# Applying the second norm per token, behind the row turns

## Chip, core and metric

The kernel runs on one core of a Trainium2 chip. The metric is the device time of one execution in microseconds; less is better. All arithmetic is float32 except a few small tables. The core has a matrix engine (TensorE, PE in the profile), a vector engine (VectorE, DVE), a scalar engine (ScalarE, ACT), GpSimd (POOL) and SyncE (SP), which issues most DMAs. PE writes into eight PSUM banks, the other engines copy results out of them.

## The reference, cut to what matters

Two transformer layers are computed on 512 tokens of width 1024. The first ends in a mixture of experts. What the change touches is the norm ahead of it, its router, and the rows that the experts receive:

```
x = x + gate1 * mixed                       # mixed = [y_rwkv, y_sb] @ w_out
h2 = rms_norm(x, norm2_g) * (1.0 + scale2) + shift2
logits = h2 @ router_w + router_b           # 32 experts
top_logit, top_idx = lax.top_k(logits, 4)
top_gate = jax.nn.softmax(top_logit, axis=-1)
# every token's row of h2 goes to its 4 experts:
# act = swiglu(row @ w1[e] + b1[e]);  y = (act @ w2[e] + b2[e]) * gate
x = x + gate2 * (sum of a token's 4 y)
```

rms_norm divides by the root of the mean square of a token's 1024 values plus 1e-6. With std that root, and g = (1 + scale2) * norm2_g, a token's row is `x * g / std + shift2`, which is also `(x * g + std * shift2) / std`; its logits are `(x * g) @ router_w / std + shift2 @ router_w + router_b`.

## The kernel before

Activations lie transposed: `xT` and `hT` are eight tiles (`KD` = 8) of 128 features by 512 tokens. `NT` = 4 blocks of 128 tokens are used where a token must lie on a partition. Each engine runs its own written program in order; there is no scheduler. Engines meet at semaphores: `filled` counts finished PSUM results in the order of a list `keys`, and `evac[b]` counts how often bank b was copied out. The class `Plan` gives each key its number (`plan.at`), its bank and its turn on the bank. On PE one float32 product appears as two instructions in the trace (a transpose as one), while the list of instructions below counts products.

The stretch around the change, by line:

- PE, `mixed_out` (L2689): the output projection `wo`. Eight results m, one per bank, each with four products for the lower half of the mixed features and, after the `oT` turns, four for the upper half. In the second pass `sum_square(1, m - 2)` (L2357) follows each m: a product of ones with the square of a finished tile, 128x512, so that the mean square of each token stands on every partition.
- DVE, L1746: `xT` = gate1 * `wo` + `xT`, one 128x512 instruction per m. ScalarE, `square` (L887): the square of that tile into `hT`.
- ScalarE, `root` (L892): std over 128x512. DVE L1753: its reciprocal, 128x512. DVE `scale_tiles` (L1441): `hT` = `xT` * rstd, eight tiles. ScalarE, `scale_shift` (L897): `hT` * gain + shift, eight tiles, each of which releases its part of the logits.
- PE, L2722: the logits `lg`, for each of eight tiles four products with 32 weight columns each, packed side by side in the array (four blocks of tokens on four groups of 32 output partitions). Then one turn `lgT` and 32 transposes (`turn`, L2340), eight results `ht` of four, which bring `hT` to rows of tokens. ScalarE copies each (`take`, L883) into `h2_tok`.
- ScalarE, L1072: one DMA stores all 512 rows (2 MB) as `h2_d` in HBM (`h_rows` in the trace). GpSimd waits for it and gathers each expert's rows from it (L816), DVE turns them (L1842), and the expert loop starts with the products of `hidden` (L2769).
- DVE, L1756 to L1803: logits plus bias, the four best per token, gates, slots. PE gives it prefix counts (`pos`, `cnt`, L2352) and `gateT` (L2740).
- SP, `load_w1(0, 0)` (L726): the eight 1 MB loads of the first expert's w1. They go into the ring where `w_out` lay and so wait for `filled` of the last result of `wo`:

```
sp.wait_ge(filled, plan.at["wo", KD - 1] + 1)
...
load_w1(0, 0)
sp.wait_ge(rows_in, 16 * GROUPS)
load_w2(0, 0)
```

Of the kernel before, what the change touches and what calls it, by code (L numbers as in the profile page):

```python
# [7 lines left out]
ALU = mybir.AluOpType  # L8
# [7 lines left out]
P = 128  # L16
# [216 lines left out]
def program(nc, a, out):  # L233
# [4 lines left out]
    keys += [("yT", t) for t in range(NT)] + [("oT", t) for t in range(NT)]  # L238
    keys += [("wo", m) for m in range(KD)]
    keys += [("lg",), ("lgT",)] + [("ht", t, i) for t in range(NT) for i in range(2)]  # L240
# [33 lines left out]
    fixed.update({("wo", m): m for m in range(KD)})  # L274
    plan = Plan(keys, fixed)

    with ExitStack() as ctx:
# [175 lines left out]
        logits_T = A(27)[:, 0:P]  # L453
        B1_ROWS = hflat[:, 0:T]
# [12 lines left out]
        GTMP = route[:, 384:416]  # L467
        POS = route[:, 416:416 + 4 * 34].rearrange("p (t e) -> p t e", t=NT)
# [402 lines left out]
        def _(act):  # L871
# [14 lines left out]
            def square(k):  # L886
                act.activation(hT[:, k, :], xT[:, k, :], ACT.Square).then_inc(sq_ready, 1)  # L887
# [160 lines left out]
            act.activation(ostd, ovar, ACT.Sqrt, scale=1.0 / HD, bias=eps(0)).then_inc(std_ready, 1)  # L1048
            for t in range(NT):
# [207 lines left out]
        def _(dve):  # L1257
# [484 lines left out]

            for m in range(KD):
# [6 lines left out]
            dve.scalar_tensor_tensor(out=gain[:, :], in0=mod[:, 32:40], scalar=1.0, in1=vec[:, VEC_AT["norm2_g"]:VEC_AT["norm2_g"] + KD],  # L1750
                                     op0=ALU.add, op1=ALU.mult).then_inc(scaled_ready, 1)
            dve.wait_ge(rs_ready, 2)
            link(dve.reciprocal(rstd, rstd))  # L1753
# [1436 lines left out]
```

## Time and profile before

| | us |
|---|---|
| median of 3 runs | 2556.3 (2550.48 to 2556.4) |
| profiled execution, its own time | 2548.55 |
| its span, first to last instruction | 2546.9 |
| PE busy | 2430.2 (95%) |
| DVE busy | 1086.0 (43%) |
| ACT busy | 406.7 (16%) |
| POOL busy | 194.2 (8%) |

The profile is of one execution. Its chain of waits follows the work that ended last back from the end, its timeline lists instructions in order of time, merged where they repeat, and its stretches give each engine's busy time between two points of the span, with the TensorE clock granted (1.00 is 2.4 GHz, 0.50 is 1.2 GHz) and the rate of the DMA engines. Engines overlap, so shares don't add up to one.

### The profile page before, as it was taken

The numbers are of one execution on the slowest core, as the hardware profiler recorded it, in microseconds if no ns is written. First come the engines' busy times: TensorE is split into PE (matmuls) and PEld (weight loads), VectorE is DVE, ScalarE is ACT, GpSimd is POOL, SyncE is SP. The second block draws the span as 40 slices with busy tenths as digits, with TensorE's granted clock in tenths as the row PEclk, the third lists the DMA queues.
The fourth block names the chain that finished last, engine by engine and source line by source line (L and its number), as shares of the span: only waits on it lengthen the run. The fifth ranks groups of instructions, "written<-read, shape, count | busy, mean of one in ns | idle before, by whom it ended". The sixth has DMA issues, their size and how long they took to land.

```text
span 2546.9 us, 49569 instructions
## 1 busy us (share of the span) xinstructions
PE 2430.2 (95%) x20506; PEld 1414.0 (56%) x20506; DVE 1086.0 (43%) x2234; ACT 406.7 (16%) x844; POOL 194.2 (8%) x249
## 2 busy tenths in 40 slices
PE   4999989896999999999999999889999998999999
PEld 2444678643344444443333434477645676888888
DVE  5563555513433333333333333556256445555541
ACT  2411243312000000000000000111234301111100
POOL 0000000000111111111211111200000000000000
PEclk9999999897999999999999999999999999999999
DMA  7433000107999999999999999741111122321221
GB/s 280 165 101 130 2 3 1 69 1 295 415 420 421 421 421 421 420 420 422 421 420 421 420 421 418 271 139 65 72 62 34 57 76 67 99 69 64 91 71 54
DMA packets 143569, 550.09 MB, mean 216 GB/s; under 512 B 16776, under 2 KB 52820, under 8 KB 94064
## 3 DMA queue, kind: packets, MB, share of 16 engines
q1 hardware_dynamic: 127248, 515.22, 51.1%
q0 software_dynamic: 13648, 31.13, 3.3%
q10 hardware_dynamic: 2576, 2.36, 0.3%
q8 instruction: 71, 1.16, 0.2%
q14 instruction: 26, 0.21, 0.0%
HBM read 536.85 MB, written 16.38 MB: 217 GB/s over the span
## 4 chain that ended last, share of the span: by engine, by line
PE 91%; DVE 4%; DMA 2%; ACT 1%; issue 1%; POOL 0%; SPq 0%; POOLq 0%; DVEq 0%; ACTq 0%
PE psum L2769 26%; PE psum L2785 13%; PE psum L2352 12%; PE psum L3119 10%; PE psum L3148 5%; PE psum L2889 4%; PE psum L3020 2%; PE psum L2689 2%; PE psum L2857 2%; PE psum L2512 2%; PE psum L3089 2%; DMA ring<-in_ada_w 1%; PE psum L2974 1%; PE psum L2657 1%; PE psum L2631 1%
## 5 line engine op out<-in xcount | busy, mean ns | idle before, releaser
L2769 PE MATMUL psum<-ring,arena 128*32 128x512 f32 x6144 | 668.0, 594 | 9.7 <-DVE arena L1842 6.3
L2769 PEld LDWEIGHTS psum<-ring,arena 128*32 128x32 f32 x6144 | 196.7, 110 | 452.7 <-issue 452.1
L2785 PE MATMUL psum<-ring,arena 128*32 128x256 f32 x6144 | 337.4, 379 | 2.1 <-DVE arena L1876 2.1
L2785 PEld LDWEIGHTS psum<-ring,arena 128*32 128x32 f32 x6144 | 200.1, 110 | 146.6 <-issue 20.7
L1842 DVE STREAM_TRANSPOSE arena<-arena 128x768 f32<-128x768 f32 x33 | 32.3, 979 | 512.6 <-PE psum L2769 512.6
L2352 PE MATMUL psum<-hT,ring 128*128 128x512 f32 x496 | 224.8, 610 | 3.3 <-ACT hT L897 3.3
L2352 PEld LDWEIGHTS psum<-hT,ring 128*128 128x128 f32 x496 | 95.5, 196 | 120.6 <-issue 118.8
L3119 PE MATMUL psum<-ring 128*128 128x256 f32 x704 | 159.1, 379 | 0.5 <-ACT arena L883 0.5
L1087 ACT ACTIVATE arena<-arena 128x768 f32<-128x768 f32 x32 | 27.0, 843 | 823.0 <-DVE arena L1862 823.0
L816 POOL DMA_INDIRECT arena<-h_rows,small x99 | 102.5, 1035 | 678.2 <-issue 647.8
L3119 PEld LDWEIGHTS psum<-ring 128*128 128x128 f32 x704 | 133.7, 190 | 19.1 <-ACT arena L883 0.9
L3119 PE MATMUL psum<-hT,ring 128*128 128x256 f32 x528 | 122.8, 383 | 7.8 <-DVE hT L1436 7.0
L829 POOL DMA_DIRECT2D expert_rows<-arena x124 | 70.3, 568 | 765.7 <-DVE arena L1882 732.8
L883 ACT ACTIVATE arena<-psum 128x256 f32<-128x256 f32 (+1 forms) x143 | 59.9, 426 | 373.1 <-PE psum L2352 122.1
L3119 PEld LDWEIGHTS psum<-hT,ring 128*128 128x128 f32 x528 | 101.4, 192 | 23.0 <-issue 7.8
L3148 PE MATMUL psum<-arena,ring 128*128 128x256 f32 x488 | 107.1, 379 | 0.6 <-DVE xT L2304 0.6
L3148 PEld LDWEIGHTS psum<-arena,ring 128*128 128x128 f32 x488 | 92.6, 190 | 13.5 <-DVE xT L2304 1.0
L1882 DVE COPY arena<-psum 128x768 f32<-128x768 f32 x31 | 29.7, 958 | 142.1 <-PE psum L2785 142.1
L1307 DVE TENSOR_TENSOR arena<-arena,psum 128x256 f32<-128x256 f32 x66 | 27.7, 419 | 115.9 <-PE psum L3119 91.5
L2689 PE MATMUL psum<-arena,ring 128*128 128x512 f32 x128 | 59.0, 617 | 0.3 <-ACT arena L1053 0.3
L2889 PE MATMUL psum<-ring 128*128 128x256 f32 x256 | 58.4, 380 | 0.5 <-ACT arena L883 0.5
L1087 ACT ACT_TABLE_LOAD x31 | 39.8, 1283 | 112.3 <-issue 112.3
(455 smaller groups left out, 2830.5 us busy)
## 6 DMA issues: line engine op xcount, KB each, us to landing
ring<-in_exp_w SPq DMA_DIRECT2D x384, 1024.0 KB, 12.7
ring<-in_w_in SPq DMA_DIRECT2D x15, 2048.0 KB, 7.7
ring<-in_ada_w SPq DMA_DIRECT2D x12, 2048.0 KB, 8.0
ring<-in_w_ffn_in SPq DMA_DIRECT2D x22, 1024.0 KB, 7.6
expert_rows<-arena POOLq DMA_DIRECT2D x124, 96.0 KB
ring<-in_w_ffn_out SPq DMA_DIRECT2D x8, 1408.0 KB, 6.8
ring<-in_w_out SPq DMA_DIRECT2D x2, 2048.0 KB, 7.7
ring<-in_w_o SPq DMA_DIRECT2D x2, 2048.0 KB, 7.7
```

The source lines that it names most:

```text
L816: pool.indirect_dma_start(XR[:, g, :], None, h2_quarters, bass.IndirectOffsetOnAxis(ap=slot_token[:, g:g + 1], axis=0), bounds_check=QT4 * ...
L829: pool.dma_start(dst, Y[q * SG:(q + 1) * SG]).then_inc(y_out, 16)
L883: act.activation(args[0], bank[plan.bank(key)][:, :] if len(args) < 3 else args[2], args[1], **kw)\
L1087: act.activation(SGM, G, ACT.Sigmoid, scale=1.702).then_inc(sig_ready, 1)
L2352: ins = mm(dst, l, r, start=(i == 0), stop=(i == len(parts) - 1))
L2512: ins = mm(dst[ps, h * HD:(h + 1) * HD], left[ps, h, :], right[ps, h, :], start=not add, stop=True, skip_group_check=True)
L2689: ins = mm(bank[b][:, :], wo_slot(k // 4)[:, k % 4, m * P:(m + 1) * P], mixT(k), start=(k == 0), stop=(k == KD - 1))
L2769: ins = mm(bank[s][q * SG:(q + 1) * SG, :], XG[:, k, s * SG:(s + 1) * SG], w[:, q], start=(k == 0), stop=(k == KD - 1))
L2785: ins = mm(bank[3 + s // 2][q * SG:(q + 1) * SG, (s % 2) * 256:(s % 2 + 1) * 256], aT2k[:, s, k // 2, k % 2, :], w2_slot(k)[:, q * 256:(q ...
L2889: ins = mm(bank[b][:, 0:HALF], left[:, k, :], right[:, k, :], start=(k == 0 and n in (1, 2, 5)), stop=(k == 3), skip_group_check=True)
L3119: ins = mm(bank[b][:, 0:HALF], left[:, k, :], right[:, k, :], start=(k == 0 and n in (1, 2, 5)), stop=(k == 3), skip_group_check=True)
L3148: ins = mm(bank[b][:, 0:HALF], left, right, start=(k == 0 and n in (1, 2, 5)), stop=(k == HK - 1), skip_group_check=True)
```

## The change

The norm's division by std is no longer applied to the tiles. The steps are:

- DVE scales each new `xT` tile by the gain alone into `hT` (L1762 after), at once behind the tile's evacuation, and logits and row turns are taken from these unnormed tiles. The squares go to a place of their own (`square1`), and `sum_square` runs one m earlier.
- PE makes `shr` (two results, ahead of the output projection): the shift as a row, repeated on all partitions, by eight 128x128 products of a broadcast column with the identity. ScalarE copies it to `shift_rows`. PE makes `rb` behind m = 3: shift2 @ router_w, eight products with 32 columns; DVE adds the bias into `logit_bias`.
- Logits 0 to 4 are computed between m = 6 and m = 7 of the projection, 5 and 6 behind m = 7, 7 after the last sum of squares.
- `stdc`: four products with one column turn std to one value per token on a partition; DVE takes its reciprocal over 128x4 (`rstd_tok`). The logits become `lgT` * rstd_tok + logit_bias, four small instructions.
- Each `ht` result is now four products of a tile with the identity (`row_turn`), not transposes, plus one product with one row of contraction (`row_shift`) that adds std * shift2 over 512 columns. For block t the row stands on partition 32 t. ScalarE's copy multiplies by `rstd_tok`.
- The reciprocal over 128x512, `scale_tiles` and `scale_shift` of this norm are gone. The order of `ht` is now i first, then t; banks of all these keys are fixed by hand.

```diff
-    keys += [("wo", m) for m in range(KD)]
-    keys += [("lg",), ("lgT",)] + [("ht", t, i) for t in range(NT) for i in range(2)]
+    keys += [("wo", m) for m in range(4)] + [("rb",)] + [("wo", m) for m in range(4, KD)]
+    keys += [("lg",), ("stdc",), ("lgT",)] + [("ht", t, i) for i in range(2) for t in range(NT)]
...
+            for i in range(2):
+                take(("shr", i), shift_rows[:, i * T:(i + 1) * T], ACT.Copy)
...
             for k in range(KD):
                 tile_evacuated(act, ("wo", k))
-                square(k)
+                square(k, square1(k))
             root(1)
-            scale_shift(1, 24)
-            act.wait_ge(top_ready, 1)
-            act.activation(TOPG, TOPG, ACT.Exp).then_inc(eg_ready, 1)
-            for t in range(NT):
-                for i in range(2):
+            tile_evacuated(act, ("stdc",))
+            for i in range(2):
+                for t in range(NT):
                     take(("ht", t, i), h2_split[:, t, 4 * i:4 * i + 4], ACT.Copy,
-                         bank[plan.bank(("ht", t, i))][:, :].rearrange("p (k q r) -> p k q r", k=4, q=QT4))
+                         bank[plan.bank(("ht", t, i))][:, :].rearrange("p (k q r) -> p k q r", k=4, q=QT4), scale=rstd_tok[:, t:t + 1])
+                if i == 0:
+                    act.wait_ge(top_ready, 1)
+                    act.activation(TOPG, TOPG, ACT.Exp).then_inc(eg_ready, 1)
...
             for m in range(KD):
                 b = plan.bank(("wo", m))
                 dve.wait_ge(filled, plan.at["wo", m] + 1)
-                dve.scalar_tensor_tensor(out=xT[:, m, :], in0=bank[b][:, :], scalar=mod[:, 16 + m:17 + m], in1=xT[:, m, :],
-                                         op0=ALU.mult, op1=ALU.add).then_inc(evac[b], 1)
-            dve.wait_ge(rs_ready, 2)
-            link(dve.reciprocal(rstd, rstd))
-            scale_tiles()
+                link_evac(dve.scalar_tensor_tensor(out=xT[:, m, :], in0=bank[b][:, :], scalar=mod[:, 16 + m:17 + m], in1=xT[:, m, :],
+                                                   op0=ALU.mult, op1=ALU.add), ("wo", m))
+                dve.tensor_scalar(hT[:, m, :], xT[:, m, :], gain[:, m:m + 1], None, ALU.mult).then_inc(h_ready, 1)
...
+            dve.wait_ge(filled, plan.at["stdc",] + 1)
+            link_evac(dve.reciprocal(rstd_tok, bank[plan.bank(("stdc",))][:, 0:NT]), ("stdc",))
...
+            def row_turn(t, i):
+                b = plan.bank(("ht", t, i))
+                pe.wait_ge(evac[b], plan.turn(("ht", t, i)))
+                for c in range(4):
+                    mm(bank[b][:, c * P:(c + 1) * P], hT[:, 4 * i + c, t * P:(t + 1) * P], ident, start=(c == 0), stop=True, skip_group_check=True)
+
+            def row_shift(t, i):
+                q = slice(t * SG, t * SG + 1)
+                mm(bank[plan.bank(("ht", t, i))][:, :], rstd[q, t * P:(t + 1) * P], shift_rows[q, i * T:(i + 1) * T],
+                   start=False, stop=True, skip_group_check=True).then_inc(filled, 1)
+
+            for m in range(KD):
+                mixed_out(m, upper)
+                if m == 3:
+                    pe.wait_ge(moe_in, 16)
+                    fill(("rb",), [(shift_cols(k), router_w[:, k, :]) for k in range(KD)], cols=EXPERTS)
+                if m >= 1:
+                    sum_square(1, m - 1)
+                if m == 6:
+                    for k in range(5):
+                        logit(k)
+            logit(5)
+            logit(6)
+            sum_square(1, KD - 1)
+            logit(KD - 1)
+            row_turn(0, 0)
+            row_turn(1, 0)
```

On PE, from the last upper products of the projection to the first copy of the counts, the program of before has (L2689 is `mixed_out`, L2357 `sum_square`, L2722 the logits, L2340 `turn`, L2352 `pos`; `psum<-cst` with `hT` is a turn against the identity):

```order
L2689 MATMUL psum<-arena,ring 128x512 x4
L2357 MATMUL psum<-hT,cst 128x512
L2689 MATMUL psum<-arena,ring 128x512 x4
L2357 MATMUL psum<-hT,cst 128x512 x3
L2722 MATMUL psum<-hT,arena 32x128 x32
L2340 MATMUL psum<-cst,arena 128x128
L2340 MATMUL psum<-cst,hT 128x128 x32
L2352 MATMUL psum<-arena,cst 128x32 x14
```

and the changed one (L2707 is `mixed_out`, L2375 `sum_square`, L2739 `logit`, L2748 `row_turn`, L2773 `stdc`, L2752 `row_shift`):

```order
L2375 MATMUL psum<-arena,cst 128x512
L2739 MATMUL psum<-hT,arena 32x128 x20
L2707 MATMUL psum<-arena,ring 128x512 x4
L2375 MATMUL psum<-arena,cst 128x512
L2739 MATMUL psum<-hT,arena 32x128 x8
L2375 MATMUL psum<-arena,cst 128x512
L2739 MATMUL psum<-hT,arena 32x128 x4
L2748 MATMUL psum<-cst,hT 128x128 x8
L2773 MATMUL psum<-cst,arena 128x1 x4
L2358 MATMUL psum<-cst,arena 128x128
L2748 MATMUL psum<-cst,hT 128x128 x8
L2752 MATMUL psum<-arena 128x512 x4
```

Five tiles' logits now stand ahead of the last four projection products, the others between the last sums of squares, and two of the four first row turns ahead of std's own turn; behind the rows shown come the turns and shifts of i = 1.

On ScalarE, from the squares to the store of the rows, before (L887 `square`, L892 `root`, L897 `scale_shift`, L1064 the exponential, L883 the copies of `ht`):

```order
L887 ACTIVATE hT<-xT 128x512 x8
L892 ACTIVATE arena<-psum,cst 128x512
L897 ACTIVATE hT<-hT,mod,gain 128x512 x8
L1064 ACT_TABLE_LOAD
L1064 ACTIVATE arena<-arena 128x16
L883 ACTIVATE arena<-psum 128x4x4x32 x8
L1072 DMA h_rows<-arena 128x4x1024
```

and changed:

```order
L896 ACTIVATE arena<-xT 128x512 x8
L901 ACTIVATE arena<-psum,cst 128x512
L892 ACTIVATE arena<-psum,small 128x4x4x32 x4
L1080 ACT_TABLE_LOAD
L1080 ACTIVATE arena<-arena 128x16
L892 ACTIVATE arena<-psum,small 128x4x4x32 x4
L1084 DMA h_rows<-arena 128x4x1024
```

The eight passes of `scale_shift` are gone, and the exponential with its table load moved between the two halves of the copies.

## Rows read from the trace of the kernel before

**Rows 1.** The page: the chain's shares by engine, and the costliest group

```profile
PE 91%; DVE 4%; DMA 2%; ACT 1%; issue 1%; POOL 0%; SPq 0%; POOLq 0%; DVEq 0%; ACTq 0%
...
L2769 PE MATMUL psum<-ring,arena 128*32 128x512 f32 x6144 | 668.0, 594 | 9.7 <-DVE arena L1842 6.3
```

**Rows 2.** Chain of waits, 575 to 620 us: start, us, what

```profile
576.25 3.43 PE psum L2689 x8
579.69 2.65 PE psum L2357 x6
...
583.08 3.36 DVE arena L1753
...
587.19 5.76 ACT hT L897 x8
...
594.06 5.52 PE psum L2340 x33
...
600.53 7.83 DMA h_rows<-arena
...
616.95 3.62 PE psum L2769 x13
```

**Rows 3.** Timeline, SP and ACT: start, us, engine, line, operation, count, idle before

```profile
579.88 4.08 SPq L726 DMA_DIRECT2D ring<-in_exp_w  x8
...
580.51 0.63 ACT L887 ACTIVATE hT<-xT 128x512 f32<-128x512 f32 x1 [3.66 <-DVE xT L1746]
...
592.96 1.28 ACT L1064 ACT_TABLE_LOAD   x1
...
597.13 3.29 ACT L883 ACTIVATE arena<-psum 128x512 f32<-128x512 f32 x6 [0.26 <-PE psum L2340]
600.53 0.42 ACTq L1072 DMA_DIRECT2D h_rows<-arena  x1
```

**Rows 4.** Stretches: length, busy time of PE, PEld, DVE, ACT, POOL, clock, DMA, GB/s

```profile
582.00:583.00 1.00, 0.32 (x1) 0.00 (x0) 0.00 (x0) 0.64 (x1) 0.00 (x0) 1.00 1.03 434
...
588.00:594.00 6.00, 5.20 (x64) 1.64 (x64) 3.66 (x7) 5.98 (x9) 0.00 (x0) 0.50 0.99 421
...
601.00:602.00 1.00, 1.00 (x11) 1.00 (x11) 0.62 (x4) 0.00 (x0) 0.00 (x0) 1.00 0.90 352
606.00:607.00 1.00, 0.00 (x0) 0.00 (x0) 0.80 (x4) 0.00 (x0) 0.00 (x0) 0.50 0.51 206
```

**Rows 5.** DMA queues in 579.9:601, 602:603, 616:622 (packets, MB), then the gathers' landing

```profile
q1 hardware_dynamic: 1121, 8.27, 95.3%
...
q10 hardware_dynamic: 98, 0.40, 99.2%
...
q1 hardware_dynamic: 270, 2.07, 89.4%
q0 software_dynamic: 6, 0.02, 1.0%
...
DMA to landing us min/median/max: 2.1/6.4/7.8
```

**Rows 6.** Timeline of PE, as rows 3; L2819 is a product with 32 rows of contraction

```profile
461.90 0.39 PE L2593 MATMUL psum<-arena,ring 128*128 128x128 f32 x2
...
463.69 0.39 PE L2598 MATMUL psum<-arena,ring 128*128 128x128 f32 x2
...
588.15 5.50 PE L2722 MATMUL psum<-hT,arena 128*32 128x128 f32 x64 [5.83 <-ACT hT L897]
...
599.42 3.21 PE L2352 MATMUL psum<-arena,cst 128*128 128x32 f32 x28
602.56 1.08 PE L2740 MATMUL psum<-cst,arena 128*32 128x128 f32 x32
...
1630.42 3.61 PE L2819 MATMUL psum<-arena 32*128 32x512 f32 x32
```

**Rows 7.** Timeline of DVE, as rows 3

```profile
579.73 0.75 DVE L1746 SCALAR_TENSOR_TENSOR xT<-psum,mod,xT 128x512 f32<-128x512 f32 x1 [3.54 <-PE psum L2689]
```

More of the change, by code:

```diff
@@ L274, in program @@
     fixed.update({("wo", m): m for m in range(KD)})
+    fixed.update({("shr", i): 6 + i for i in range(2)})
+    fixed["rb",], fixed["lg",], fixed["lgT",], fixed["stdc",] = 1, 1, 1, 0
+    fixed.update({("ht", t, i): (2, 3, 4, 5, 6, 7, 2, 3)[NT * i + t] for t in range(NT) for i in range(2)})
+    fixed.update({("pos", t): (0, 1, 4, 5)[t] for t in range(NT)})
+    fixed["cnt",], fixed["gateT",] = 6, 7
     plan = Plan(keys, fixed)
@@ L453, in program @@
         logits_T = A(27)[:, 0:P]
+        square1 = lambda k: A(18 + k)
+        shift_rows = A(8, 2)
+        rstd_tok = small[:, 112:112 + NT]
         B1_ROWS = hflat[:, 0:T]
@@ L884, in take, with square @@
                    .then_inc(evac[plan.bank(key)], 1)
-            def square(k):
-                act.activation(hT[:, k, :], xT[:, k, :], ACT.Square).then_inc(sq_ready, 1)
+            def square(k, dst=None):
+                act.activation(hT[:, k, :] if dst is None else dst, xT[:, k, :], ACT.Square).then_inc(sq_ready, 1)
             def root(stage):
@@ L1741, in _ @@
                 dve.tensor_tensor(o, o, ostd[:, t * NH:(t + 1) * NH, None].to_broadcast([P, NH, HD]), ALU.mult).then_inc(on_ready, 1)
+            link(dve.scalar_tensor_tensor(out=gain[:, :], in0=mod[:, 32:40], scalar=1.0, in1=vec[:, VEC_AT["norm2_g"]:VEC_AT["norm2_g"] + KD],
+                                          op0=ALU.add, op1=ALU.mult))
             for m in range(KD):
@@ L2692, in _ @@
             lower, upper = range(4), range(4, KD)
+            shift_cols = lambda k: mod[:, 24 + k:25 + k].to_broadcast([P, P])
+            for i in range(2):
+                b = plan.bank(("shr", i))
+                pe.wait_ge(evac[b], plan.turn(("shr", i)))
+                for c in range(4):
+                    ins = mm(bank[b][:, c * P:(c + 1) * P], shift_cols(4 * i + c), ident, start=True, stop=True)
+                ins.then_inc(filled, 1)
             pe.wait_ge(wo_in, 16)
@@ L2707, in _, with logit @@
                 tile_evacuated(pe, ("oT", t))
-            for m in range(KD):
-                mixed_out(m, upper)
-                if m >= 2:
-                    sum_square(1, m - 2)
-            for k in range(KD - 2, KD):
-                sum_square(1, k)
-            pe.wait_ge(moe_in, 16)
-            b = plan.bank(("lg",))
-            pe.wait_ge(evac[b], plan.turn(("lg",)))
-            for k in range(KD):
+            def logit(k):
+                b = plan.bank(("lg",))
+                if k == 0:
+                    pe.wait_ge(evac[b], plan.turn(("lg",)))
                 pe.wait_ge(h_ready, KD + k + 1)
@@ L2726, in _ @@
             turn(("lgT",), [logits_T])
+            row_turn(2, 0)
+            row_turn(3, 0)
             for t in range(NT):
-                ts = slice(t * P, (t + 1) * P)
-                for i in range(2):
-                    turn(("ht", t, i), [hT[:, 4 * i + c, ts] for c in range(4)])
+                row_shift(t, 0)
+            for ts in ((0, 1), (2, 3)):
+                for t in ts:
+                    row_turn(t, 1)
+                for t in ts:
+                    row_shift(t, 1)
             pe.wait_ge(route_ready, 1)
```

24 lines of the change are left out of this document (18 added, 6 removed).

## Prediction

> **What bounds the kernel now.** I read the page first: one TensorE program whose chain of waits is 91% PE, with 10 us of idle time ahead of the 6144 instructions of the expert loop's largest group, none of it put down to a load [rows 1]. So only what lengthens or shortens that chain around the second norm counts. The chain between 575 and 617 us comes next [rows 2]. The reader is to see in it that the last product of the output projection ends at 579.69, that three sums of squares, a root, a reciprocal of 3.36 us and eight ScalarE passes of 0.72 us follow in single file, then 33 transposes and the copy-out, and that at 600.53 the chain leaves the engines: the store of the normed rows to HBM takes 7.83 us, until 608.37. GpSimd's queue, three gathers and a DVE transpose follow, and the first expert product starts at 616.95. From 608.37 to 616.95 (8.58 us) everything waits for the store; nothing in it is touched.
>
> The third view is the issue of DMAs [rows 3]. SyncE issues (that takes 4.08 us) the eight 1 MB loads of the first expert's w1 at 579.88, released by the same last product (`wo`, 7), and ScalarE issues the 2 MB store at 600.53. The fourth is the table of stretches [rows 4] with the split of the DMA bytes [rows 5]: full rate is reached in 582 to 583 (434 GB/s), holds until 606 to 607, where it falls to 206, and there is no hole between. 8.27 MB on the loads' queue have moved by 601.0, nearly the whole 8.39 MB of the eight loads; in the microsecond after 602 only the store's queue (q10) moves anything. So the store began 0.5 us before the loads were through and ran right behind them. The landing at 608.37 is as much the end of **one unbroken train of 10.5 MB that starts with w1's issue** as it is the end of the chain of engines. That is the fact on which I build: taking work away behind 579.88 helps only as far as the store can get ahead of the loads, and putting PE work before it moves the train.
>
> **The change part by part.**
>
> *Put ahead of the last `wo` product, all on PE, which has no gap there.* A product of 128x128 by 128 columns costs 0.224 us: eight of them, two instructions each, stand between 461.90 and 463.69 [rows 6]. A 128x512 one costs 3.43/4 = 0.86 [rows 2]. One with 32 columns costs the same 0.224 (28 instructions, 14 products, from 599.42 to 602.56). One of the four-way packed 32-column products costs 1.08/16 = 0.068.
> - `shr`, 8 products against the identity: 8 x 0.224 = 1.79. At the half clock that was granted in 588 to 594 [rows 4] they would be 3.6.
> - `rb`, 8 products with 32 columns: 1.79.
> - The sums of squares run one tile earlier (m-1 in place of m-2), so one more of them is ahead of the last product: 0.86. Their inputs are there: DVE 0.75 and ScalarE 0.63 [rows 3, 7] fit into a step of 3.43 + 0.86 us, and so does the new scaling on DVE, which I bound by the same 0.75. Those go at nothing; without this cover the scaling would be up to 0.75 a tile.
> - Logits 0 to 4: 20 packed products of 0.068 = 1.35. Upper bound: the pace of before, 5.76/8 = 0.72 a tile, set there by ScalarE, gives 3.6.
>
> Sum 1.79 + 1.79 + 0.86 + 1.35 = **5.8 us**, bounds 5.8 and 9.9 (with 3.6 for the shifts and for the logits). The last product ends at 585.5 and w1 is issued at 585.7. I take the low end, since PE has every input early here. What goes against taking the packed logits so cheaply is a rule of the Trainium skill, TensorEngine Tiling (Array Packing), Key Properties: changing the tiling mode drains the engine. Packed logits inside full-array products add two such changes ahead of the last product. The trace has one change, at 602.56, where the packed product starts while the unpacked one before it is still shown busy (599.42 + 3.21); by the rule, with each drain priced at what the last small instruction lasts (3.21 - 27 x 0.112 = 0.18, an estimate), the sum would be 6.2.
>
> *Behind it, PE to copy-out.* Sum of squares 6 ends at 586.4, logits 5 and 6 at 586.9, square 7 is ready at 585.5 + 1.45 = 587.0, its sum ends at 587.9 and the root, 0.74 behind the sums as before (582.34 to 583.08), at 588.6. Logit 7 and row turns (0,0), (1,0), which are real products now (4 x 0.224 = 0.9 each, where a transpose took 0.167), end at 589.9. The 5.83 us of idle PE before the logits, the 3.36 us reciprocal and the eight paced ScalarE passes are gone. The four one-column products and the turned logits take 0.6, the turns (2,0), (3,0) 1.8: 592.3. Row shifts have one row of contraction in four different row groups; the four-way packed 32-row products of the trace go at 3.61/16 = 0.226 each [rows 6], so four take 0.9: 593.2; one after the other they would be 3.4. Then turns 1.8, shifts 0.9, turns 1.8, shifts 0.9: PE ends at 598.5. ScalarE copies at 0.57 apiece [rows 3], loads its table for the exponential (1.28 [rows 3]) behind the first four instead of ahead of all, and has two copies left when PE ends: **the store is issued at 599.7**, against 600.53. Unpacked shifts would make it 604. The routing on DVE starts earlier too, but the chain went through the store and not through the routing, so that is worth nothing.
>
> *The train.* Before it took 28.5 us from w1's issue to the store's landing. Behind 585.7 the loads alone last until 606.8; the store is issued 7 us before that (3 us with unpacked shifts; what delays the loads delays it as much). If it is done last, the landing is 585.7 + 28.5 - 0.3 = 613.9: the 0.3 is for the dip while the store started (352 GB/s in 601 to 602). That is **5.5 us later** than 608.37. How two queues share is the open price. The nearest rows: a 128 KB gather took 2.1 us on idle queues, 6.4 at the median and 7.8 at most among the experts' loads, and of 616 to 622 the loads' queue had 2.07 MB and the gathers' 0.02. So queues with smaller packets come off worse than by bytes. Store packets are 4 KB (98 for 0.40 MB), load packets 7.4 KB (1121 for 8.27 MB). By turns of one packet the store has a third: at 610.3 the loads are through, 0.7 MB of it is left, and it ends with the train. I take this.
>
> The Trainium skill, DMA: Bandwidth & Descriptors, Queues, rings and completion order, says that each DMA engine alternates between the queues by packet. The rows on the gathers agree in direction; no stretch of this trace has both bulk queues loaded long enough to read the shares. With packets of equal bytes by its rule the landing would be that of the second rival.
>
> From the landing on the same 8.58 us follow, then the expert loop, whose products waited for no load [rows 1]; it starts later and lasts as long. PE stands idle ahead of it as it did before, so the clock is no difference there. The profiled execution was 2548.55 us (span 2546.9): it becomes 2548.55 + 5.5 = 2554.1. It lay 7.8 us under the median of the three runs; to 2556.3 I add the same 5.5: **2561.8 us**, 0.2% slower. About 0.3% (7.7 us) is what a measurement of this kernel can tell from no change.
>
> **Rivals.**
> 1. *The store shares by bytes.* Both queues move at half rate from 600.2: 4.2 MB at 0.42 MB per us is 10 us, landing 612.0, +3.6, 2559.9. For it: both sit on the same 16 engines. Against: the gather rows.
> 2. *The store goes as if alone.* 599.7 + 7.8 = 607.5, -0.9, 2555.4. w1 lands by 612.5, still ahead of the first product. Against: again the gathers, slowed threefold.
> 3. *The change gains more than it costs*, by a shorter chain (no reciprocal, no eight passes). By engines alone the tail shrinks from 20.8 us (579.69 to 600.5) to 14.2, and if loads did not matter and w1 were no burden, it gives 5.8 - 6.6, which is rival 2 again. A gain of over 0.3% has no place to come from.
> 4. *Slower by more than can be missed*: the clock. It was at half for 588 to 594, after 5.83 us of idle PE [rows 4, 6]. The new tail is made of small products with short waits. Were it granted half throughout, the 13 us of PE work behind the last product would be 26, the store would be issued at 613 and land at 621: +12.7, 2569. It decides from an issue later than 606.5, when the store no longer finds loads to hide behind, which is a tail 7 us longer than worked out. Against it: PE has no idle time over 0.2 us in the new tail.
>
> **How the numbers follow.** Store last with the train 0.62 (2560 to 2564), by bytes 0.18, as if alone 0.05, clock 0.13 (2564 to 2569), something else 0.02. The range is 2553 to 2568: the costs run from +3.6 to +9.6, the upper end being the 9.9 of the bounds less 0.3; above it the range goes 2 us into the clock's case, and below it takes in that the runs of before lie up to 5.8 us under their median (2550.5 + 3.6, less 1). Slower by over 0.3%: the clock's 0.13 and the part of the first case that bounds and scatter carry beyond 7.7 us, 0.12, together 0.25. Faster by over 0.3%: 0.03. Within: 0.72.
>
> **What would show it.** The issue of w1 some 5.8 us later against the last product of before, PE's row of `shr` near 1.8 us and logits 0 to 4 near 1.4; the store issued near 599.7; its landing not 7.8 but some 14 us after issue; the clock at full level until PE's idle time before the expert loop; an expert loop of the same length. I am wrong if the store keeps its 7.8 us beside the loads, if the shifts or logits don't pack, or if the loop itself changes its length because loads and products start in another phase.

## The result, and the profile after

The changed kernel took 2563.4 us (median of 11 runs, 2557.4 to 2568.8) against 2554.8 us for the kernel before beside it on the same chip (11 runs, 2549.5 to 2559.2). The ratio is 1.0032, with a 95% interval of 1.0022 to 1.0042: slower by 8.2 us (5.6 to 10.7), where 5.5 was forecast. The time lies in the range, 1.6 us above the forecast; whether the loss is over 0.3% or under, the interval doesn't tell.

The bound is the one of [rows 1], one PE chain, a little longer; the page of the changed kernel shows its share and its costliest group:

```profile
PE 92%; DVE 3%; DMA 2%; ACT 1%; issue 1%; POOL 0%; SPq 0%; POOLq 0%; DVEq 0%; ACTq 0%
...
L2825 PE MATMUL psum<-ring,arena 128*32 128x512 f32 x6144 | 668.9, 595 | 14.3 <-DVE arena L1860 11.0
```

The chain of waits of the changed kernel, from `shr` to the first expert product (start, us, what; L2716 is `shr`, L2707 `mixed_out`, L2370 `rb`, L2739 `logit`, L2375 `sum_square`, L2748 `row_turn`, L2773 `stdc`, L2752 `row_shift`), answers to [rows 2]:

```profile
513.79 3.01 PE psum L2716 x16
516.80 20.60 PE psum L2707 x48
...
563.73 1.71 PE psum L2370 x16
...
579.25 1.23 PE psum L2739 x40
580.47 3.65 PE psum L2707 x8
...
587.09 1.98 PE psum L2748 x16
589.08 0.98 PE psum L2773 x8
590.31 1.79 PE psum L2748 x16
592.10 1.07 PE psum L2752 x8
...
598.19 1.11 PE psum L2752 x4
599.87 0.69 ACT arena L892
600.65 13.22 DMA h_rows<-arena
...
622.45 17.92 PE psum L2825 x149
```

The reciprocal over 512 columns and the eight ScalarE passes are gone from it, and PE runs on. But the store to HBM, issued at 600.65 where it was issued at 600.53 before, lasts 13.22 us in place of 7.83 and lands at 613.88, not at 608.37. The first expert product starts at 622.45, which is 5.50 us later than at 616.95. The timeline of SP and ScalarE's queue answers to [rows 3]:

```profile
584.30 4.02 SPq L735 DMA_DIRECT2D ring<-in_exp_w  x8
...
600.65 0.42 ACTq L1084 DMA_DIRECT2D h_rows<-arena  x1
```

From the issue of w1 at 584.30 (579.88 before, +4.42) to the landing are 29.6 us; before they were 28.5.

How the store fares beside the loads is in the split of the DMA bytes by queue (packets, MB, share of the busy time; q1 carries the loads, q10 the store). The changed kernel in 600.6 to 602, 602 to 604, 604 to 606, 606 to 607 and 608 to 610:

```profile
q1 hardware_dynamic: 84, 0.57, 96.4%
...
q1 hardware_dynamic: 107, 0.75, 99.3%
...
q1 hardware_dynamic: 61, 0.50, 78.0%
q10 hardware_dynamic: 36, 0.15, 18.8%
...
q1 hardware_dynamic: 33, 0.26, 74.9%
q10 hardware_dynamic: 29, 0.12, 28.9%
...
q10 hardware_dynamic: 199, 0.82, 98.9%
```

When the store was issued, some 2.2 MB of the loads were still to come. For 3.4 us it moved nothing; in the kernel before its queue had moved its first packets within 1 us of the issue (5 of them in 600.53 to 601.5). In the next 2 us it moved 0.15 MB, in 606 to 607 it had 29 packets where the loads had 33, and 0.82 of its 2.1 MB went in two microseconds in which the loads had all but run out. So it started late, then ran beside the loads packet for packet, and did most of its work behind them. e1 below shows the middle part for longer.

Where the clock was at half is the second thing that moved. Stretches of the changed kernel (columns as in [rows 4]):

```profile
513.80:516.80 3.00, 3.00 (x17) 3.00 (x18) 2.41 (x6) 0.92 (x2) 0.00 (x0) 0.61 0.00 0
...
541.10:545.00 3.90, 3.86 (x9) 1.82 (x10) 0.00 (x0) 1.02 (x4) 0.00 (x0) 1.00 0.00 0
...
648.20:651.70 3.50, 3.46 (x24) 1.04 (x28) 3.40 (x5) 0.00 (x0) 0.00 (x0) 0.65 1.02 419
...
1621.90:1625.40 3.50, 3.45 (x36) 1.85 (x40) 3.46 (x16) 0.00 (x0) 1.86 (x4) 0.52 0.95 351
```

and two of the same places of the program in the kernel before:

```profile
539.10:543.00 3.90, 3.90 (x5) 1.63 (x6) 0.00 (x0) 0.98 (x4) 0.00 (x0) 0.56 0.00 0
...
643.50:647.00 3.50, 3.45 (x32) 1.11 (x36) 3.40 (x5) 0.00 (x0) 0.00 (x0) 1.00 1.02 419
```

The spans of the two profiled executions differ by 10.3 us (2557.2 and 2546.9). By the first expert product 5.5 of it is there. The other 4.8 lie behind it, 0.9 in the expert loop up to its last `hidden` group and 3.9 behind that. Each part holds a group of products in which the clock was low at its start in the one profile and full in the other; the first is the second group of `hidden` products. From the timeline of PE, changed kernel first, then before:

```profile
648.24 22.50 PE L2825 MATMUL psum<-ring,arena 128*32 128x512 f32 x192 [3.38 <-DVE arena L1881]
...
1621.95 12.25 PE L2841 MATMUL psum<-ring,arena 128*32 128x256 f32 x192 [2.13 <-DVE arena L1894]
```

```profile
643.55 20.81 PE L2769 MATMUL psum<-ring,arena 128*32 128x512 f32 x192 [3.39 <-DVE arena L1863]
...
1615.56 10.57 PE L2785 MATMUL psum<-ring,arena 128*32 128x256 f32 x192 [2.13 <-DVE arena L1876]
```

The instructions and their inputs are the same; each group is 1.7 us longer with the clock at 0.65 and 0.52 over its first 3.5 us. These two make 3.4 of the 4.8 us; the first `hidden` group gave 0.8 back (22.22 against 23.03), and what is left was not traced to single places.

### The profile page after: what moved, and what is told of

The parts are those of the page before. It is cut to its first block, busy times and chain, and to the rows that moved or that the text cites. A ratio compares the mean times of both kernels' runs of the same rounds, so it can differ in the third digit from the quotient of the medians.

```text
span 2557.2 us, 49749 instructions
## 1 busy us (share of the span) xinstructions
PE 2440.8 (95%) x20594; PEld 1424.4 (56%) x20594; DVE 1081.9 (42%) x2238; ACT 402.8 (16%) x838; POOL 195.4 (8%) x249
## 4 chain that ended last, share of the span: by engine, by line
PE 92%; DVE 3%; DMA 2%; ACT 1%; issue 1%; POOL 0%; SPq 0%; POOLq 0%; DVEq 0%; ACTq 0%
PE psum L2825 26%; PE psum L2841 13%; PE psum L2370 12%; PE psum L3175 10%; PE psum L3204 5%; PE psum L2945 4%; PE psum L3076 2%; PE psum L2707 2%; PE psum L2913 2%; PE psum L2530 2%; PE psum L3145 2%; DMA ring<-in_ada_w 1%; PE psum L3030 1%; PE psum L2649 1%; PE psum L3041 1%
## 5 line engine op out<-in xcount | busy, mean ns | idle before, releaser
L2370 PE MATMUL psum<-hT,ring 128*128 128x512 f32 x496 | 223.9, 608 | 3.3 <-ACT hT L906 3.3
L2370 PEld LDWEIGHTS psum<-hT,ring 128*128 128x128 f32 x496 | 94.9, 195 | 120.1 <-issue 118.4
L892 ACT ACTIVATE arena<-psum 128x256 f32<-128x256 f32 (+1 forms) x137 | 56.9, 419 | 374.2 <-PE psum L2370 122.4
L1900 DVE COPY arena<-psum 128x768 f32<-128x768 f32 x31 | 29.7, 958 | 142.2 <-PE psum L2841 142.2
L2707 PE MATMUL psum<-arena,ring 128*128 128x512 f32 x128 | 56.4, 594 | 0.3 <-ACT arena L1064 0.3
```

The costliest lines, as they stand in the source:

```text
L892: act.activation(args[0], bank[plan.bank(key)][:, :] if len(args) < 3 else args[2], args[1], **kw)\
L2370: ins = mm(dst, l, r, start=(i == 0), stop=(i == len(parts) - 1))
L2707: ins = mm(bank[b][:, :], wo_slot(k // 4)[:, k % 4, m * P:(m + 1) * P], mixT(k), start=(k == 0), stop=(k == KD - 1))
```

## The experiments

Theories. **Train**: the landing of the store comes a fixed 28 to 30 us behind the issue of w1, and the loss is what PE has to do ahead of that issue. **Chain**: the loss is in the engines' own chain, and the loads have no part in it.

Two experiments test the train from its two sides, one that moves only the loads of the kernel before, and one that takes them out of the way in both.

**e1_loads_late**: the kernel before, with w1's issue held until ScalarE has scaled the first tile of the second norm.

```diff
+            sp.wait_ge(h_ready, KD + 1)
             load_w1(0, 0)
```

> The kernel before, with one more wait on SyncE: the eight loads of the first expert's w1 are issued when the first normed tile is ready (587.9 in the profile of before) and not at 579.88, 8.0 us later. Nothing else is touched; the store of the rows is issued at 600.5 as before. Theory (one train of 10.5 MB from w1's issue to the store's landing): landing 8.0 us later, near 616.4, the first expert product near 625, the time 8 us (0.3%) above before. Rival (the chain of engines sets the landing, the store goes beside the loads): landing near 608.4 or up to 2 us later, the time within 0.1% of before.

Measured: 1.0030 (1.0019 to 1.0042), 7.7 us slower, with not one instruction of the engines changed. Its timeline of SP, its chain of waits, and for 609 to 618 the split of the DMA bytes and the stretch:

```profile
592.79 4.12 SPq L726 DMA_DIRECT2D ring<-in_exp_w  x8
...
604.75 17.05 DMA h_rows<-arena
...
630.37 1.91 PE psum L2770 x5
...
q1 hardware_dynamic: 327, 2.38, 63.2%
q10 hardware_dynamic: 337, 1.38, 37.2%
...
609.00:618.00 9.00, 0.54 (x8) 0.37 (x8) 4.12 (x22) 1.28 (x1) 0.00 (x0) 0.63 1.00 418
```

The store took 17.05 us, and landed 29.0 behind w1's issue. Counted from the first projection product, w1 was issued 7.0 us later than before (8.0 expected), the store 1.7 us sooner, and the first expert product came 7.5 us later. Delaying the loads alone makes the loss; the chain theory gave none.

This is also the run in which both queues had work for long. From 604.75 to 608 the store moved nothing; then, over nine microseconds, it had 337 packets and the loads 327, so 37% of the bytes went to the store, and the two together moved 418 GB/s.

**e2_before_loads_early** and **e3_after_loads_early**: the same edit to the kernel before and to the changed one. w1's eight tiles are loaded as their places in the ring come free, four of them behind the last `oT`, two behind `wo` 0 and two behind `wo` 7, so that 6 MB are out of the way before the store.

```diff
+            def first_w1(*ks):
+                for k in ks:
+                    sp.dma_start(w1_slot(k), w1_d[0:1, k].rearrange("o p n -> p (o n)")).then_inc(w1_in[k], 16)
+            sp.wait_ge(filled, plan.at["oT", NT - 1] + 1)
+            first_w1(0, 1, 2, 3)
+            sp.wait_ge(filled, plan.at["wo", 0] + 1)
+            first_w1(6, 7)
             sp.wait_ge(filled, plan.at["wo", KD - 1] + 1)
+            first_w1(4, 5)
...
-            load_w1(0, 0)
```

> The kernel before with w1's loads spread over the time in which their ring slots come free: slots 0 to 3 behind the turns of the attention rows, 6 and 7 behind the first result of the second projection pass, only 4 and 5 (2 MB) behind the last. Theory: the train is gone; of before it hid hardly anything (the store was issued 0.5 us before the loads ended), so landing at 607.5 to 608.3 and the time 0 to 1 us below before, not measurable. Rival (loads alongside the projection slow PE or take its ring reads): the projection gets longer and the time rises by 1 us or more.

> The changed kernel with the same early loads. Theory: the store, issued at 600.65 in the profile of after, lands after 7.0 to 7.8 us instead of 13.2, near 608, the first expert product near 616.7: the 5.5 us that the change lost at this place come back, time 5 to 6 us below the changed kernel and within 0.1% of before and of the kernel before with early loads. If the loss of the changed kernel had another source (its added PE work, the clock in the expert loop) its time stays 0.2 to 0.3% above before.

Measured: e2 0.9998 (0.9986 to 1.0010), e3 1.0003 (0.9990 to 1.0017). The loss of the change is gone with the train: by the ratios e3 is 6 to 7 us faster than the changed kernel (1.0032 and, in e5 below, 1.0027). In its chain the store takes 8.18 us (7.0 to 7.8 expected):

```profile
607.90 8.18 DMA h_rows<-arena
```

The kernel before gains next to nothing by the same edit. In e2 the store lands in 6.5 us, but the chain no longer goes through it:

```profile
608.20 0.24 DVE small L1858
608.47 0.05 POOLq L820
```

The store, issued at 599.8, had landed at 606.3; GpSimd went on at 608.47, released by DVE's slots of the routing. So behind the train the **routing** is next late, some 2 us under it.

**e4_before_early_split**: e2 with the store in two halves, from SP, the first as soon as two blocks are copied.

```diff
+            for half in range(2):
+                for t in (2 * half, 2 * half + 1):
+                    for i in range(2):
+                        tile_evacuated(sp, ("ht", t, i))
+                sp.dma_start(h2_d.rearrange("(t p) n -> p t n", p=P)[:, 2 * half:2 * half + 2], h2_tok[:, 2 * half:2 * half + 2]).then_inc(h2_out, 16)
...
-            pool.wait_ge(h2_out, 16)
+            pool.wait_ge(h2_out, 32)
...
-            act.dma_start(h2_d.rearrange("(t p) n -> p t n", p=P), h2_tok).then_inc(h2_out, 16)
```

> The kernel before with early loads, and the store of the rows cut in two halves of 256 tokens, issued by SyncE as each half is copied out. Theory: the second half (1 MB) takes 5 us instead of 7.8, landing near 606, 2 to 3 us below before. A rival is that a store's time is mostly fixed (2 us of start and end) or that two stores cost their issue twice: landing at 607 or later, no gain.

Measured: 0.9997 (0.9984 to 1.0009), and in the profile 37.0 us from the last projection product's start to the first expert product, where e2 has 37.2. No gain, as expected when the routing is the later one.

**e5_after_again**: the changed kernel once more, with nothing edited, to see how well a ratio repeats.

> The changed kernel, unchanged, once more. The first series gave 1.0032 (1.0022 to 1.0042), 8 us, where the train alone is 5.5 us; the profile had 4.8 us more, all where the clock was at half. If these are chances of the single execution, the first product stands again some 39 us behind the last projection product and this series lies between 5 and 8 us above before; if they belong to the changed kernel, it repeats 8 us or more and the profile shows the same half-clock stretches in the second pass of the expert loop, in its last pass and in the combination.

Measured: 1.0027 (1.0017 to 1.0038), 6.9 us; store issued at 604.6 behind w1 at 588.20, landed at 617.55, 29.4 behind w1's issue. The stage repeats to 0.2 us, though the profiled execution is 11 us longer (span 2568.3), nearly all of it before the projection and in the part behind the expert loop. The two groups that were long in the first profile are long again, from its timeline of PE:

```profile
652.12 22.50 PE L2825 MATMUL psum<-ring,arena 128*32 128x512 f32 x192 [3.38 <-DVE arena L1881]
...
1625.83 12.25 PE L2841 MATMUL psum<-ring,arena 128*32 128x256 f32 x192 [2.12 <-DVE arena L1894]
```

**e6_logits_behind**: the changed kernel with logits 0 to 4 behind the last projection product.

```diff
-                if m == 6:
-                    for k in range(5):
-                        logit(k)
-            logit(5)
-            logit(6)
+            for k in range(7):
+                logit(k)
```

> The changed kernel with all eight tiles' logits behind the last projection product (five of them stood ahead of it). Train theory: w1's issue 1.2 us earlier against the start of the projection's second pass, the store issued at the same time, its landing 1.2 us earlier. If the landing followed the store's issue it would stay where it is. In time 1 us, within the scatter; the profile decides.

Measured: 1.0036 (1.0023 to 1.0050). In the profile the store was issued at 598.33 and landed 12.40 later, 29.7 behind w1:

```profile
581.03 4.02 SPq L735 DMA_DIRECT2D ring<-in_exp_w  x8
...
598.33 0.42 ACTq L1084 DMA_DIRECT2D h_rows<-arena  x1
```

From the first projection product to the first expert product it took 104.5 us, the changed kernel 105.8: the 1.2 us forecast is in the stage. The time can't show so little, and it lies on the other side (1.0036 against 1.0032 and 1.0027): inconclusive.

**e7_early_no_shift**: e3 without the shift's whole part: `shr`, `rb`, ScalarE's copies of `shr` and the row shifts are left out, so that it computes the norm without shift2.

```diff
-            for i in range(2):
-                take(("shr", i), shift_rows[:, i * T:(i + 1) * T], ACT.Copy)
...
-                    fill(("rb",), [(shift_cols(k), router_w[:, k, :]) for k in range(KD)], cols=EXPERTS)
...
-            for t in range(NT):
-                row_shift(t, 0)
```

> The changed kernel with early loads, and without the shift: the products of shr and rb, the copies of shr and the eight row shifts are left out (the rows lack shift2, the logits its product). It shows what the constants cost. Theory: all of it is on PE's path; against the changed kernel with early loads the projection starts its products 3 us earlier, its second pass is 1.7 us shorter, and the row shifts (3.2 us of PE) go too, of which ScalarE's copies hide 1 us or so: first expert product 6 to 7 us earlier, the time 2 to 6 us below before. If the constants were hidden: within 1 us of it.

Measured: 0.9979 (0.9969 to 0.9989), 5.4 us under the kernel before and 6 under e3. From its timeline of PE (the last `mixed_out` and the first `hidden` products):

```profile
579.29 3.70 PE L2709 MATMUL psum<-arena,ring 128*128 128x512 f32 x8
...
611.69 3.71 PE L2813 MATMUL psum<-ring,arena 128*32 128x512 f32 x20 [6.00 <-DVE arena L1862]
```

So a norm per token without the shift gains about 5 us against the kernel before, with its loads late (0.9979) or early (e2, 0.9998), and carrying the shift through it costs about as much again.

**e8_before_again**: the kernel before, unedited, for a second profile.

> The kernel before, unchanged, once more, for its profile alone: the length from the last projection product to the first expert product is 37.8 us again within 1 us, and the half-clock stretches elsewhere fall in other places than in its first profile if they are chance.

Measured: one execution, 2550.8 us. The store takes 7.91 us and lands 28.5 behind w1's issue (579.1), against 7.83 and 28.5; from the first projection product to the first expert product it is 103.6 against 103.5, and the loop to its last `hidden` group takes 985.3 against 985.4. The two groups that are long in the changed kernel are short here too (20.81 and 10.57), and at the start of the projection's second pass the clock is low again (0.60 in 539 to 543). Of the later half-clock stretches one moved, from about 1838 to about 1820 us. So they lie in part where they lay and in part not.

**e9_dve_copies**: the changed kernel, with the copies of i = 1 on DVE, which adds the shift there, so that four row shifts fall away and two engines copy.

```diff
+            for t in range(NT):
+                b = plan.bank(("ht", t, 1))
+                dve.wait_ge(filled, plan.at["ht", t, 1] + 1)
+                dve.scalar_tensor_tensor(out=h2_half(t, 1), in0=by_quarter(bank[b][:, :]), scalar=rstd_tok[:, t:t + 1],
+                                         in1=by_quarter(shift_rows[:, T:2 * T]), op0=ALU.mult, op1=ALU.add).then_inc(evac[b], 1)
...
-            for ts in ((0, 1), (2, 3)):
-                for t in ts:
-                    row_turn(t, 1)
-                for t in ts:
-                    row_shift(t, 1)
+            for t in range(NT):
+                row_turn(t, 1)
```

> The changed kernel with late loads, but the second half of the rows (i = 1) copied by VectorE, which multiplies by the token's reciprocal and adds the shift row in the same instruction, so that four of the eight row shifts leave PE (2.1 us) and the copies are shared by two engines. The store is issued some 2.7 us earlier against the last projection product (about 13.8 us behind it instead of 16.5). Train theory: the landing does not move, since w1's loads end the train at the same time; first expert product 39 us behind the last projection product as in the changed kernel, time 1.0025 to 1.0032 of before. Rival (landing follows the store's issue): 2.7 us better than the changed kernel.

Measured: 1.0030 (1.0018 to 1.0043). Its timeline of SP and its chain:

```profile
586.52 4.01 SPq L737 DMA_DIRECT2D ring<-in_exp_w  x8
...
600.06 15.59 DMA h_rows<-arena
```

The store was issued 14.4 us behind the start of the last projection product and not 17.2, and landed 30.0 behind it (30.4): 2.8 us of work taken out behind w1's issue brought 0.4. In 605 to 610 the store's queue moved 177 packets and the loads' 182: here too they went one for one.

**e10_early_dve_copies**: the edits of e3 and e9 together, the loads early and the copies on two engines.

> The same with early loads. Now the 2.7 us of the store's issue must come out: first expert product some 31 us behind the last projection product (33.9 in the changed kernel with early loads), time 2 to 3 us below that kernel, near 0.999 of before. Rival: the routing on VectorE, delayed by four copies, now ends after the landing and takes the gain.

**e12_early_dve_again** is the same kernel in a later job.

> The changed kernel with early loads and the second half of the rows copied by VectorE, unchanged, once more. The first series gave 0.9987 (0.9975 to 0.9999) of before. If it is really faster than the kernel before, this series lies between 0.9975 and 0.9995 too, with the first expert product again some 31 us behind the last projection product; if the first was luck, it lies at 1.000.

Measured: e10 0.9987 (0.9975 to 0.9999), e12 1.0008 (0.9996 to 1.0020). In both profiles the first expert product starts 31.4 and 31.5 us behind the last projection product (33.9 in e3), so that part is some 2.5 us shorter as expected, yet the small gain of the first job was not there in the second; together they lie at 1.000. The chain of e10 shows what is last when neither loads nor store are:

```profile
596.47 0.75 DVE arena L1804
...
606.56 0.24 DVE small L1880
606.82 0.05 POOLq L831
```

The store had landed at 603.8; the copies stand on DVE ahead of the routing (L1804 is the copy), and GpSimd waits for DVE's slots until 606.82.

**e11_early_dve_gap**: e10 with `shr` moved ahead of the last head's `values`, where PE waits anyway.

```diff
+            for i in range(2):
+                b = plan.bank(("shr", i))
+                pe.wait_ge(evac[b], plan.turn(("shr", i)))
+                for c in range(4):
+                    ins = mm(quarters(bank[b][:, :], c), shift_cols(4 * i + c), ident, start=True, stop=True)
+                ins.then_inc(filled, 1)
             values(NH - 1)
```

> The same, and the shift row's products (shr) ahead of the last head's values, where PE waits 1.57 us for ScalarE, instead of behind them. Theory: 1.5 us of the 3.0 go into the wait, time 1 to 2 us below the kernel without this, near 0.9985 of before; it would be the fastest version with a full computation. Rival: ScalarE's weights come later behind the added work or the wait moves on, no gain.

Measured: 0.9990 (0.9978 to 1.0002), 2.6 us under the kernel before, not told from e10 or from nothing. The first projection product starts at 513.5 (516.1 in e10), but from it to the last one are 68.6 us (66.9): at the start of the projection's second pass the granted clock was 0.66 (537 to 542), where e10 had 1.00 (540 to 545), and 1.7 of the 2.6 us went back.

**All of them together.** Between the first projection product and the first expert product there is nothing but this stage. The second column is its length in the profile, the third that length less the 103.5 us of before, plus the 3.0 of `shr` where that stands ahead of the stage; the fourth is the ratio, the fifth its interval in us of 2555.

| kernel | stage, us | by the stage | ratio | measured, us |
|---|---|---|---|---|
| changed | 105.8 | +5.3 | 1.0032 | +5.6 to +10.7 |
| e5, the same | 105.6 | +5.1 | 1.0027 | +4.3 to +9.7 |
| e9, late loads, DVE copies | 105.7 | +5.2 | 1.0030 | +4.6 to +11.0 |
| e6, late loads, logits behind | 104.5 | +4.0 | 1.0036 | +5.9 to +12.8 |
| e1, before, loads late | 111.0 | +7.5 | 1.0030 | +4.9 to +10.7 |
| e2, before, loads early | 101.7 | -1.8 | 0.9998 | -3.6 to +2.6 |
| e4, the same, split store | 102.7 | -0.8 | 0.9997 | -4.1 to +2.3 |
| e3, changed, loads early | 100.8 | +0.3 | 1.0003 | -2.6 to +4.3 |
| e10, e3 with DVE copies | 98.3 | -2.2 | 0.9987 | -6.4 to -0.3 |
| e12, the same | 99.0 | -1.5 | 1.0008 | -1.0 to +5.1 |
| e11, `shr` in the gap | 100.0 | -3.5 | 0.9990 | -5.6 to +0.5 |
| e7, no shift | 96.1 | -7.4 | 0.9979 | -7.9 to -2.8 |

The stage sorts the kernels as the ratios do in the main: late loads and an added delay 4 us or more above, early loads near the kernel before, no shift below. It is no finer than that. The four changed kernels with late loads were measured some 2 to 5 us above their stage (it lies below the interval for the changed kernel and for e6, inside for the other two), and e12 lies 3.5 us above it, outside its interval as well. **That part stays open.** Half-clock stretches behind the stage are the nearest candidate, and the profiles don't settle it. The two long groups (22.50 and 12.25 us where others have 20.81 and 10.57) stand in both profiles of the changed kernel and in neither of the kernel before, but e1 and e4, which have the engines' work of the kernel before, have them too, and e6 and e9, which have nearly that of the changed one, don't. And the profiled executions of e6 and e9 were among the shortest of their series (2557.0 us where the median is 2566.6, and 2558.5 where it is 2562.8). No version with the full computation was shown to be faster than the kernel before.

## Why the prediction was right, and where it was not

**What bounds it** was right. That the store's landing is the end of a train which starts with w1's issue was the fact I built on. The time was only 1.6 us above the forecast because the kernel before had a median 1.5 us below the 2556.3 I started from; what counts is the difference, 8.2 us against 5.5. Seven profiles with late loads give, from w1's issue to the landing, 28.5, 28.5, 29.0, 29.1, 29.4, 29.6 and 29.7 us, while the store's own time in them goes from 7.83 to 17.05. e1 made the loss by moving the loads alone, and e3 took it away by moving them out.

**Ahead of the last `wo` product, 5.8 us: too much by 1.4**, in two errors of opposite sign. `shr` was priced at 1.79 (full clock), but stood in a stretch with a granted clock of 0.61 and took 3.01; my upper bound for it, 3.6, was the nearer. `rb` took 1.71 (forecast 1.79), the sum of squares 0.86, the logits 1.23 (1.35), and the last products behind them 3.65 where four-product groups took 3.43 [rows 2]. `rb`, the sum, the logits and 0.22 more on those last products make 4.0, but the second pass of the projection grew by 2.4 only, and its first by -1.1 (20.60 against 21.71). What I got wrong is that I added costs to a stretch whose clock I took as given: before, 539 to 543 ran at 0.56, and after, the same products at 1.00. So of about 7.0 us of added products 2.6 came back, and the issue moved by 4.42 (to 584.30, forecast 585.7).

**The drain.** The rows show 1.23 us for the 20 packed products and 0.22 more on the group behind them. The Trainium skill, TensorEngine Tiling (Array Packing), Key Properties, says that a change of mode drains the engine; 0.22 agrees with a drain of the size I had estimated (0.18) for one of the two changes, though a row can't say that it is one. The sum by that rule, 6.2, would be further off, for the reason above.

**PE to copy-out, 14.2 us: 16.5** (584.12 to 600.65). The terms that were small are all a little larger. To the end of the first two turns it was 5.0 and not 4.4; `stdc` and the turned logits 1.23 and not 0.6 (0.98 and 0.26 in the chain); each pair of row turns 1.98 or 1.79 and not 1.8, and each set of shifts 1.07 and not 0.9. The half clock of rival 4 was not there up to PE's end of the turns at 599.4 (1.00 in 584 to 599.4); my sign, full clock until PE's idle time, failed behind it, at 0.50 in 602 to 604 with PE busy, in products on which the store doesn't wait. All of this changed nothing of the landing, as e9 shows, whose store left 2.8 us sooner and landed 0.4 sooner.

**The train, 28.2 us: 29.6.** The share that I gave the store, a third by turns of one packet, held once it had started: 37% of the bytes over nine microseconds in e1. What I had not priced is the start. With loads queued, the store moved nothing for 3 to 4 us in the changed kernel, e1, e6 and e9, where it took about 1 us in the kernel before. My reading that the store ends with the train held, so that a late start doesn't matter by itself. But around the start the rate was lower, as the stretches of the changed kernel show:

```profile
600.65:604.00 3.35, 3.35 (x33) 3.24 (x36) 1.19 (x7) 0.00 (x0) 0.00 (x0) 0.62 0.99 389
604.00:608.00 4.00, 1.18 (x24) 0.67 (x16) 1.63 (x10) 0.60 (x1) 0.00 (x0) 0.50 0.99 355
608.00:613.90 5.90, 0.53 (x8) 0.36 (x8) 2.93 (x18) 1.28 (x1) 0.00 (x0) 0.50 0.66 270
```

In the first the loads are alone, at 389 GB/s, in the second both move, at 355, where the train ran at 421 before; in the third the store is nearly alone and ends. Two queues at work are not what lowers the rate, since e1 had 418 with both over nine microseconds; e1 had its dip before that, 315 in 608 to 609, while the store started. What makes the dip is not shown. I had taken 0.3 us off for a dip that would go; it moved and grew. The term for the train was therefore 1.4 too small and the one ahead 1.4 too large, and they cancel: the landing was +5.51 against 5.5. That agreement is luck, and a reader should trust the mechanism more than the last digit.

**The rule on queues.** The Trainium skill, DMA: Bandwidth & Descriptors, Queues, rings and completion order, has each engine alternate between queues by packet. The rows of e1 (337 packets against 327) and e9 (177 against 182) agree, by the profile's own count of packets. The late start (191 packets of the loads and none of the store in 600.6 to 604 of the changed kernel) is not told by turns of one such packet, and no run here shows its cause. One slip in my text: with packets of equal bytes each queue would have half, which is the first rival and not the second.

**From the landing on** 8.57 us, forecast 8.58. **The loop** took 986.3 us to the last `hidden` group against 985.4, and the parts behind it 948.5 against 944.6; I had written nothing for either. Against the profiled execution the forecast was 2554.1 and it was 2558.9. Of these 4.8 us two groups with a low clock at their start make 3.4; for the median runs the gap is about 2.7 (8.2 less 5.5), and is the open part above.

**The rivals.** By bytes (+3.6) fails by the packets of e1, where the store had 37% and not half of the bytes, and by the landing. As if alone (-0.9) fails by the store's 13.22 us. The gain was rightly put at nothing here, but for a narrower reason than I gave: I wrote that there was no place for it to come from. With the loads out of the way e7 gains 5.4, and e3 shows why the full change doesn't, since `shr`, `rb` and the shifts together take it up. The routing, which I called worth nothing, is so only under the train: in e2, e4, e10 and e12 it is what the first expert product waits for.

## What to carry to other kernels

When a store must land before the next stage and large loads stand on another queue, look for an unbroken train of full-rate DMA and see where it begins: here what delayed the first load delayed the landing, and work saved behind it bought almost nothing (2.8 us saved, 0.4 gained). Before taking work out of such a tail, move the loads out of its way, as their places come free, and see what is next late; here it was the routing, 2 us below. Moving the loads alone gained nothing measurable in the kernel before (e2). And where work is moved into a stretch that PE already runs at half clock, price it at both clocks, and expect the clock of what stands behind it to change too.

## What the runs showed of the hardware

- A 2 MB store issued on ScalarE's queue with about a quarter of 8.39 MB of loads still to come on SyncE's moved no byte for 3.4 us (600.6 to 604); in e1, e5, e6 and e9 it lasted 17.05, 12.99, 12.40 and 15.59 us, always ending 29 to 30 us behind the loads' issue. With most of the loads gone it took 6.5 to 8.2.
- Once started, store and loads went packet for packet: 337 against 327 in nine microseconds of e1, 4 KB packets against loads of 7.3 KB on average, at 418 GB/s together, so that the store had 37% of the bytes.
- The same products come out 1.7 us longer or shorter a group according to the clock at their start (22.50 and 20.81 us for 192). Within 35 runs of the kernel before, time and mean granted clock go together with a correlation of -0.80, some 1.9 us for each 0.001 of clock, which is most of the scatter and not small beside the stage differences in the table.
- Two row shifts into two row groups took 1.06 and 1.11 us, four into four took 1.07: here packed products with one row of contraction cost by the set and not by the product.
